# A hybrid decoder trunk with a routed mixture of experts: tables and rows in rings of three, loops of three experts, and scaled rows stored chunk by chunk

### Which function is being tuned?

```python
def hier_moe(h, wg, bg, we, be, w_gu, w_down):
    t = h.reshape(-1, D)
    ...
    w = p_grp * top_p / jnp.sum(top_p, axis=-1, keepdims=True)
    eid = grp[:, None] * EXPERTS_PER_GROUP + top_i
    gates = jnp.sum(jax.nn.one_hot(eid, N_EXPERTS, dtype=jnp.float32) * w[..., None], axis=1)

    def expert(acc, inp):
        wgu, wd, g = inp
        a, u = jnp.split(t @ wgu, 2, axis=-1)
        y = (jax.nn.silu(a) * u) @ wd
        return acc + g[:, None].astype(y.dtype) * y, None

    out, _ = lax.scan(expert, jnp.zeros_like(t), (w_gu, w_down, gates.T))
    return out.reshape(Bsz, S, D)
```

### What was edited?

Dispatch tables, gate tables and gathered rows each get three buffers, one per expert of a loop's turn. VectorE builds the first three dispatch tables at once and then one table of 64 elements per partition in every step; GpSimd builds the gate table of one expert in a single operation of 256 elements per partition, in place of eight operations of 96 for three experts. TensorE, VectorE, ScalarE and GpSimd loop nine times over three experts, with five unrolled behind the loop. ScalarE stores the scaled rows `XN` chunk by chunk: it reads `H` with a step of four elements and writes runs of 128; the gather, which read with a step of four, reads 256 neighbouring elements. The gate and slot tables lose their padding of four columns and the two memsets for it. The loop on SyncE and the order of the steps on TensorE stay.

```diff
-GATED = TB * LANES
-SW = 36
-        XE = [WK1[:, i * KC * CAP:(i + 1) * KC * CAP].rearrange("p (j q s) -> p j q s", j=2, q=LANES) for i in range(2)]
-        LR = WK1[:, 2 * KC * CAP:2 * KC * CAP + YL]
-        GD = WK3[:, 0:2 * TB * GRP * P].rearrange("p (b t e c) -> p b t e c", b=2, t=TB, e=GRP)
-        PD = WK4[:, 0:2 * TB * GRP * CAP].rearrange("p (b t e c) -> p b t e c", b=2, t=TB, e=GRP)
+        XE = [WK1[:, i * KC * CAP:(i + 1) * KC * CAP].rearrange("p (j q s) -> p j q s", j=2, q=LANES) for i in range(GRP)]
+        LR = WK1[:, GRP * KC * CAP:GRP * KC * CAP + YL]
+        GD = WK3[:, 0:GRP * TB * P].rearrange("p (e t c) -> p e t c", e=GRP, t=TB)
+        PD = WK4[:, 0:GRP * TB * CAP].rearrange("p (e t c) -> p e t c", e=GRP, t=TB)
...
-            def build_gates(es, buf, e, n, count):
+            def build_gates(es, buf, e, count):
                 pool.wait_ge(es.dispatch_built, count)
-                for t in range(TB):
-                    for lane in range(LANES):
-                        gp.tensor_tensor(GD[:, buf, t, 0:n, lane * CAP:(lane + 1) * CAP], PD[:, buf, t, 0:n, :],
-                                         gate[:, t, bass.ds(e, n)].unsqueeze(2).to_broadcast([P, n, CAP]),
-                                         ALU.mult).then_inc(es.gates_built, 1)
+                gp.tensor_tensor(GD[:, buf].rearrange("p t (q c) -> p t q c", q=LANES),
+                                 PD[:, buf].unsqueeze(2).to_broadcast([P, TB, LANES, CAP]),
+                                 gate[:, :, bass.ds(e, 1)].unsqueeze(3).to_broadcast([P, TB, LANES, CAP]),
+                                 ALU.mult).then_inc(es.gates_built, 1)
...
-                build_gates(es, 0, 0, GRP, 1)
-                build_gates(es, 1, GRP, GRP, 2)
-                with pool.Fori(0, 4) as it:
-                    for b in range(2):
-                        pool.wait_ge(ss.turned, it * 6 + (3 * b + 3))
-                        build_gates(es, b, it * 6 + (6 + 3 * b), GRP, it * 2 + (b + 3))
-                pool.wait_ge(ss.turned, 27)
-                build_gates(es, 0, 30, GRP, 11)
+                for e in range(GRP):
+                    build_gates(es, e, e, e + 1)
+                with pool.Fori(0, 9) as it:
+                    for j in range(GRP):
+                        pool.wait_ge(ss.turned, it * GRP + (j + 1))
+                        build_gates(es, j, it * GRP + (GRP + j), it * GRP + (GRP + j + 1))
...
             def gather(ss, pd, count):
-                        x = XN[:, t, :].rearrange("c (i p k) -> c i k p", i=2, k=4)[:, q // 2, 2 * (q % 2):2 * (q % 2) + 2, :]
-                        last = mm(PS[CAP * q:CAP * (q + 1), B_XG, 0:YL].rearrange("c (k p) -> c k p", k=2), pd[:, t], x,
+                        last = mm(PS[CAP * q:CAP * (q + 1), B_XG, 0:YL], pd[:, t], XN[:, t, q * YL:(q + 1) * YL],
                                   start=(t == 0), stop=(t == TB - 1), tile_position=(0, CAP * q))
...
-                with pe.Fori(0, 4) as it:
-                    for j6 in range(6):
-                        step(j6, it * 6 + j6, it * 2 + j6 // 3)
-                for e in range(24, NE):
-                    step(e % 6, e, e // 3, last=(e == NE - 1), next2=(e + 2 < NE))
+                with pe.Fori(0, 9) as it:
+                    for j in range(GRP):
+                        step(j, it * GRP + j, it)
+                for e in range(27, NE):
+                    step(e % GRP, e, e // GRP, last=(e == NE - 1), next2=(e + 2 < NE))
...
                 def scale(t):
                     act.wait_ge(block_rstd, TB * l + t + 1)
-                    af(XN[:, t, :], H[:, t, :], ACT.Identity, scale=rstd[:, t:t + 1]).then_inc(rows_scaled, 1)
+                    af(XN[:, t, :].rearrange("c (i k p) -> c i k p", i=2, k=4), H[:, t, :].rearrange("c (i p k) -> c i k p", i=2, k=4),
+                       ACT.Identity, scale=rstd[:, t:t + 1]).then_inc(rows_scaled, 1)
...
                 def build_dispatch(es_, buf, e, n):
-                    nc.vector.tensor_tensor(PD[:, buf, :, 0:n, :],
+                    nc.vector.tensor_tensor(PD[:, buf:buf + n].rearrange("p e t c -> p t e c"),
                                             slot[:, :, bass.ds(e, n)].unsqueeze(3).to_broadcast([P, TB, n, CAP]),
                                             slot_iota[:].unsqueeze(1).unsqueeze(1).to_broadcast([P, TB, n, CAP]),
-                                            ALU.is_equal).then_inc(es_.dispatch_built, 1)
+                                            ALU.is_equal).then_inc(es_.dispatch_built, n)
...
-                def step(j6, e, third, last=False, next2=True, next_tables=True):
+                def step(j, e, last=False, next2=True, next3=True):
                     take_turned(e + 1)
                     if not last:
                         times_up(e + 2)
                     if next2:
-                        take_gathered(j6 % 2, e + 3)
-                    if j6 % 3 == 0 and next_tables:
-                        dve.wait_ge(es.gates_built, third * GATED + GATED)
-                        build_dispatch(es, (j6 // 3) % 2, e + 6, GRP)
+                        take_gathered((j + 2) % GRP, e + 3)
+                    if next3:
+                        dve.wait_ge(es.gates_built, e + 1)
+                        build_dispatch(es, j, e + GRP, 1)
```

More of the change, by code:

```diff
@@ L163, in by_block @@
             return r.rearrange("p (t g) j -> p t g j", t=TB)
-        gate = WK1[:, 1536:1536 + TB * SW].rearrange("p (t n) -> p t n", t=TB)
-        slot = WK2[:, 1536:1536 + TB * SW].rearrange("p (t n) -> p t n", t=TB)
+        gate = WK1[:, 1536:1536 + TB * NE].rearrange("p (t n) -> p t n", t=TB)
+        slot = WK2[:, 1536:1536 + TB * NE].rearrange("p (t n) -> p t n", t=TB)
         XTw = XT[:, :, :].rearrange("p a b -> p (a b)")
@@ L519, in expert_layer @@
                 pool.wait_ge(gates_ready, l + 1)
-                build_gates(es, 0, 0, GRP, 1)
-                build_gates(es, 1, GRP, GRP, 2)
-                with pool.Fori(0, 4) as it:
-                    for b in range(2):
-                        pool.wait_ge(ss.turned, it * 6 + (3 * b + 3))
-                        build_gates(es, b, it * 6 + (6 + 3 * b), GRP, it * 2 + (b + 3))
-                pool.wait_ge(ss.turned, 27)
-                build_gates(es, 0, 30, GRP, 11)
+                for e in range(GRP):
[4 more added lines that the diff above has]
+                        build_gates(es, j, it * GRP + (GRP + j), it * GRP + (GRP + j + 1))
+                for e in range(30, NE):
+                    pool.wait_ge(ss.turned, e - GRP + 1)
+                    build_gates(es, e % GRP, e, e + 1)
                 with pool.If(most > CAP):
@@ L530, in expert_layer @@
                         with pool.Fori(0, NE) as e:
-                            build_gates(xs, 0, e, 1, r * NE + e + 1)
+                            build_gates(xs, 0, e, r * NE + e + 1)
                     pool.wait_ge(xs.combined, (ROUNDS - 1) * NE + 1)
@@ L861, in expert_layer, with fetch, begin, step @@
                 pe.wait_ge(rows_scaled, TB * (l + 1))
[L863 to L873, removed]
+                def fetch(j, e):
+                    pe.wait_ge(es.dispatch_built, e + 1)
+                    gather(ss, PD[:, j], e)
+                def begin(j, e, third, between=None):
+                    s0, s1 = unit_slot(l, j, 0), unit_slot(l, j, 1)
+                    up(ss, XE[j], rows(s0), rows(s1), (landed[s0], unit_count(l, j, 0, third)),
+                       (landed[s1], unit_count(l, j, 1, third)), e + 1, between)
+                def step(j, e, third, last=False, next2=True):
+                    turn(es, ss, GD[:, j], e + 1)
                     if next2:
-                        fetch((j6 + 2) % 6, e + 2, third + (2 if j6 % 3 else 1))
-                    s2 = unit_slot(l, j6, 2)
-                    down(ss, rows(s2), (landed[s2], unit_count(l, j6, 2, third)), e + 1)
+                        fetch((j + 2) % GRP, e + 2)
+                    s2 = unit_slot(l, j, 2)
+                    down(ss, rows(s2), (landed[s2], unit_count(l, j, 2, third)), e + 1)
                     if not last:
-                        begin((j6 + 1) % 6, e + 1, third + (1 if j6 % 3 == 2 else 0))
+                        begin((j + 1) % GRP, e + 1, third + (1 if j == GRP - 1 else 0))
                     if next2:
@@ L882, in step @@
                     combine(es, ss, e + 1)
-                pe.wait_ge(es.dispatch_built, 1)
-                gather(ss, PD[:, 0, :, 0, :], 0)
+                fetch(0, 0)
                 turn_rows(ss, 1)
-                begin(0, 0, 0, lambda: fetch(1, 1, 1))
+                begin(0, 0, 0, lambda: fetch(1, 1))
                 turn_rows(ss, 2)
@@ L905, in expert_layer @@
                             pe.wait_ge(xs.dispatch_built, n + 1)
-                            gather(ss, PD[:, 0, :, 0, :], NE + n)
+                            gather(ss, PD[:, 0], NE + n)
                             turn_rows(ss, NE + n + 1)
```

(22 more changed lines are left out.)

### What did one profiled run look like?

The page is one execution under the profiler, slowest core; times in us unless marked ns, Lnnn a source line. Parts: engine busy times, 40 slices in busy tenths (PEclk is TensorE's granted clock), DMA queues, the critical chain, the costliest instruction groups (busy, mean ns, idle before and its releaser), DMA issues.

```text
span 1214.2 us, 23345 instructions
## 1 busy us (share of the span) xinstructions
PE 954.9 (79%) x10257; PEld 551.4 (45%) x10257; DVE 293.4 (24%) x627; ACT 217.6 (18%) x462; POOL 95.0 (8%) x250
## 2 busy tenths in 40 slices
PE   7999998968758757667669999898777676677674
PEld 6978654433323323333339977453333333333332
DVE  3487522100101110110027874211011011011001
ACT  3564121100000000000017653110000000000001
POOL 1020201100000000000000011100000000000000
PEclk9999799988979879998979999898998989988988
DMA  9624658999999999999996538899999999999996
GB/s 342 194 81 187 289 202 366 427 425 426 427 427 425 427 426 425 429 427 426 426 384 247 185 138 330 338 428 427 428 429 428 430 428 428 429 429 426 427 426 267
DMA packets 50664, 444.82 MB, mean 366 GB/s; under 512 B 8794, under 2 KB 8980, under 8 KB 26004
## 3 DMA queue, kind: packets, MB, share of 16 engines
q1 hardware_dynamic: 50580, 443.54, 88.1%
HBM read 442.48 MB, written 1.05 MB: 365 GB/s over the span
## 4 chain that ended last, share of the span: by engine, by line
DMA 59%; PE 34%; DVE 3%; issue 2%; ACT 1%; POOL 0%; SPq 0%; POOLq 0%; DVEq 0%; ACTq 0%
DMA ring<-in_expert_w_gu_dram 59%; PE PS L647 13%; PE PS L806 7%; PE PS L589 2%; PE PS L788 2%; PE PS L824 2%; PE PS L680 1%; PE PS L836 1%; PE PS L738 1%; PE PS L603 1%; PE PS L747 1%; PE PS L581 0%; DVE ring L369 0%; PE PS L795 0%; PE PS L719 0%
## 5 line engine op out<-in xcount | busy, mean ns | idle before, releaser
L806 PE MATMUL PS<-ring,WK 128*32 128x256 f32 x4096 | 285.8, 428 | 186.2 <-DMA ring<-in_expert_w_gu_dram 185.0
L806 PEld LDWEIGHTS PS<-ring,WK 128*32 128x32 f32 x4096 | 142.7, 120 | 316.9 <-DMA ring<-in_expert_w_gu_dram 182.6
L1597 DVE TENSOR_TENSOR WK<-WK,PS 128x128 f32<-128x128 f32 x64 | 18.4, 288 | 693.3 <-ACT WK L1241 693.3
L788 PE MATMUL PS<-XN,WK 128*32 128x256 f32 x1024 | 131.3, 629 | 14.0 <-issue 14.0
L824 PE MATMUL PS<-ring,WK 128*32 128x256 f32 x2048 | 128.0, 386 | 1.2 <-DMA ring<-in_expert_w_down_dram 1.2
L505 POOL TENSOR_TENSOR WK<-WK 128x96 f32<-128x96 f32 x176 | 54.8, 349 | 697.0 <-PE PS L816 675.7
L824 PEld LDWEIGHTS PS<-ring,WK 128*32 128x32 f32 x2048 | 71.2, 115 | 70.9 <-issue 37.6
L836 PE MATMUL PS<-XT,WK 32*128 32x256 f32 x1024 | 96.9, 450 | 6.7 <-ACT XT L1245 1.0
L1241 ACT ACTIVATE WK<-PS 128x128 f32<-128x128 f32 x64 | 17.8, 278 | 433.6 <-PE PS L806 433.5
L1237 ACT COPY WK<-PS 128x256 f32<-128x256 f32 x64 | 23.8, 373 | 288.1 <-PE PS L788 288.1
L1426 DVE TENSOR_TENSOR ring_rounded<-ring,ring_rounded 128x2048 fp32r<-128x2048 f32 x26 | 60.4, 2334 | 40.3 <-ACT ring_rounded L1141 40.1
(11 more groups left out here) (230 smaller groups left out, 794.6 us busy)
## 6 DMA issues: line engine op xcount, KB each, us to landing
ring<-in_expert_w_gu_dram SPq DMA_DIRECT2D x128, 2048.0 KB, 41.2
ring<-in_expert_w_down_dram SPq DMA_DIRECT2D x64, 2048.0 KB, 39.4
ring<-in_a_w_in_dram SPq DMA_DIRECT2D x8, 2048.0 KB, 15.2
ring<-in_w_kv_dram SPq DMA_DIRECT2D x4, 2048.0 KB, 21.4
ring<-in_a_w_out_dram SPq DMA_DIRECT2D x2, 2048.0 KB, 7.9
ring<-in_b_w_q_dram SPq DMA_DIRECT2D x2, 2048.0 KB, 31.7
ring<-in_b_w_out_dram SPq DMA_DIRECT2D x2, 2048.0 KB, 8.3
H<-in_x_dram SPq DMA_DIRECT2D x2, 512.0 KB, 4.1
```

The lines of the kernel that those rows point to most:

```text
L788: last = mm(PS[CAP * q:CAP * (q + 1), B_XG, 0:YL].rearrange("c (k p) -> c k p", k=2), pd[:, t], x, start=(t == 0), stop=(t == TB - 1), til ...
L806: last = mm(PS[CAP * q:CAP * (q + 1), B_GU, 0:2 * FL].rearrange("p (a f) -> p a f", a=2), xe[:, k % 2, k // 2, :], cw[:, :, q, :], start=( ...
```

### What were the times without the change?

| | |
|---|---|
| time, median of 3 | 1215.56 us (1211.68 to 1219.3) |
| profiled execution | 1215.93 us, span 1214.2 us |
| PE busy | 954.9 us (79%) |
| DVE / ACT / POOL busy | 293.4 / 217.6 / 95.0 us |
| DMA | 444.82 MB, mean 366 GB/s |
| chain that ended last | DMA 59%, PE 34%, DVE 3%, issue 2% |
| gathers (L788) | 1024 matmuls, 131.3 us busy, mean 629 ns |
| up (L806) | 4096 matmuls, 285.8 us busy, mean 428 ns |
| down (L824) | 2048 matmuls, 128.0 us busy, mean 386 ns |
| gate tables (L505, POOL) | 176 operations of 96 elements, 54.8 us busy, mean 349 ns |

### Did it help?

The kernel now needs 0.82% less time.

The kernel after takes 1205.88 us (median of 19 runs, 1203.75 to 1210.12) against 1215.52 us, a ratio of 0.9918 with a 95% interval of 0.9907 to 0.993: 8.5 to 11.3 us faster. The forecast was 1213.5 us with a range of 1208 to 1221.

What follows compares the result with a forecast made beforehand. The prediction took the weight stream to bound the kernel where the change acts, with only the first gather of each layer saving time: 1215.6 - 2.1 = 1213.5 us, range 1208 to 1221.

Steps and rivals of the forecast that it cites:

- the loop turns every three experts, and each turn costs 10 us of issue: TensorE's expert loop: three experts cost 3 x 8.2 + 10 = 35 us against 44 us of stream, so it stays hidden.
- The stream is full, so what happens inside the loop is hidden: Expert loop, 230 to 318 us: DMA full at 426 GB/s; faster TensorE, VectorE or GpSimd only waits longer for weights.
- The term of 2.1 us for the gather at the start of each layer: First gather of each layer's experts, ahead of the first freed slot: the faster gather saves 2 x 1.05 us.
- The mechanism ahead of it: All 64 gathers: contiguous reads save some 65 us of TensorE time, nearly all off the path.
- the sum had 0.87: One gather of 16 matmuls at 54 ns each: 0.87 us in place of 1.93, about 1.05 us less.
- two times 1.05 us: One saving of 1.05 us at the first gather of each of the two layers.
- That their work is off the path: ScalarE's strided read is done before the gather is asked for, and the tables are off the path; no saving counted.
- The strongest way to slower: Turns of the expert loop: TensorE's stops grow past the margin, 1.5 us over in each of 16 turns, about 1238 us.

### Why was the prediction wrong?

**The cause of the gain.** TensorE's loop of three experts needs no code loaded while it turns, and the weight stream, which bounds the experts, no longer shares its DMA engines with code. With only TensorE's loop put back to six experts the ratio went from 0.9918 to 1.0017 of the kernel before, about 12 us, the whole gain and a little more. In the profiles the code queue (q8 instruction) goes from 73 packets to 33 and back to 73, and by the steps between landings the weights of the two layers come late by 8 us in all in the kernel before and by nothing after the change. The eight profiles, with either layout and whatever the other engines' loops, line up by the packets of code in the stretch from the first freed slot (SyncE's first issue into it) to the landing of the last up weights (the end of TensorE's wait for them):

| TensorE's loop, layer | code packets in the stretch | stretch, us |
|---|---|---|
| of three, both layers (2 profiles) | 7 | 425.1 to 425.3 |
| of six, second layer (5 profiles) | 13 or 14 | 426.4 to 426.9 |
| written out, both layers (1 profile) | 32 | 429.6 and 429.7 |
| of six, first layer (5 profiles) | 41 | 432.5 to 432.7 |

Each further packet goes with 0.18 to 0.22 us. The loop written out has no stops, so at its 0.18 us the stops can own at most about 1.4 of the 7.4 us that the loop of six loses in the first layer; this is an estimate from the table. The stretches hold 9 of the 12 us. Some 2 us more lie between the last up weights of the first layer and the first gather of the second, 137.8 and 138.5 us with the loop of three against 139.4 to 141.3 us in the six other profiles; what makes them is open. The loop of three by itself in the kernel before, with its two buffers of rows, was not run.

**The step that failed: "the loop turns every three experts, and each turn costs 10 us of issue".** I had read the three stops of TensorE (5.9 and 4.1 us each) as the price of a turn, multiplied it by more turns, and found it hidden behind the weights. They were not the price of a turn but of loading its code again: with three experts per turn there is no such stop at all. The kernel before showed it already. These are its waits of TensorE from 770 to 1200 us, where the same loop of six turns over the experts of the second layer:

```profile
PE PS L806 <- DMA ring<-in_expert_w_gu_dram: 103.8, 51, 3.9
PE PS L824 <- DMA ring<-in_expert_w_down_dram: 0.8, 1, 0.8
```

There is no stop for issue among them, and from 860 to 1040 us no packet of code. I also asked of them only whether TensorE could make up for the time. It could; the cost was on the other side, in the stream. TensorE needs 264 matmuls and weight loads for an expert, so 1584 for six and 792 for three, besides its waits; a code packet is 16.4 KB (1.20 MB in 73). The Trainium skill (Runtime: NRT & Kernel Launch, Instruction fetch mechanics) says that TensorE holds 128 KiB of code, 2048 instructions, and refills it in blocks of 16 KiB through DMA. The trace agrees with the block: 16.4 KB. By that size both loop bodies would fit: written out, the code came at 19 packets from 250 to 516 us, the time of 18 experts, so six experts are an estimated six to seven blocks of the eight that 128 KiB hold. The loop of three turned without a packet, and so did the loop of six in the second layer. In the first layer the loop of six loaded nine packets per turn, more than its own length; there the trace does not agree, and what parts the two layers is open. The same section says that the fetch is mostly hidden and that kernels prefer full unrolling where possible. Here the measurement decides otherwise: with its 32 experts written out TensorE had no stop for issue from 220 to 620 us nor from 770 to 1200 us, but 50 packets more were loaded than with the loop of three, the weights landed late by 9.1 us in the two layers, and the time was 1.0015 of the kernel before, the whole gain lost.

**"The stream is full, so what happens inside the loop is hidden".** That the stream bounds was right, and that it was full too: 426 GB/s from 230 to 318 us before. But full of what? From 250 to 570 us it carried 135.86 MB of weights and 31 packets of code, after the change 137.12 MB and none. The difference of 1% is easily passed over in a rate of 426 against 429 GB/s and adds up to 7.4 us in the first layer. The way to see it is the landing times: 14.69 us per expert, with a step 1.4 us too long five times. Forty packets cost 8 to 9 us, about 0.2 us each, though they are only 0.66 MB, which at 428 GB/s would be 1.5 us. A packet of code takes about 1 us of a single DMA engine (0.6% of 16 engines in 320 us for 31 packets), and about eight packets went with each late landing. My reading, argued and not shown, is that the packets hold up some engines more than others and a unit waits for the last of them. One figure points to it: in the first layer's stretch of the table the kernel before moved 182.88 MB of weights and the kernel after 181.16 MB, so by the time the last up unit had landed, 1.7 MB more of what lies behind it had been moved already. How the packets are spread over the engines isn't shown.

**The term of 2.1 us for the gather at the start of each layer.** The mechanism ahead of it was right: gathers became faster by 61 us in all (65 were forecast; a gather took 1.07 us where the sum had 0.87), and 62 us more of waiting for weights took their place. Of the two times 1.05 us, one came and one did not. In the second layer the first gather took 1.07 us in place of 2.00:

```profile
762.61 2.00 PE L788 MATMUL PS<-XN,WK 128*32 128x256 f32 x16 [0.77 <-issue]
```

```profile
756.02 1.07 PE L785 MATMUL PS<-XN,WK 128*32 128x256 f32 x16 [0.84 <-issue]
```

and the first half up began 2.58 us behind its start in place of 3.76. In the first layer the gather gained nothing, and the first slot was freed 7.20 us after its start against 5.66 in the kernel before. What I had not counted is the clock. In both kernels TensorE was nearly idle from 182 to 184 us while the router ran (busy for 0.27 us before and 0.51 us after), but the granted clock stayed at 1.00 in the kernel before and fell to 0.50, that is 1.2 GHz, in the kernel after. First the kernel before, then the kernel after (length, PE, PEld, DVE, ACT, POOL busy, clock, DMA share, GB/s):

```profile
186.00:188.00 2.00, 0.93 (x10) 0.36 (x10) 0.63 (x3) 0.37 (x1) 0.00 (x0) 1.00 0.72 307
```

```profile
186.00:188.00 2.00, 1.52 (x14) 0.45 (x6) 0.01 (x1) 0.37 (x1) 0.00 (x0) 0.50 0.99 426
188.00:190.00 2.00, 1.41 (x14) 0.60 (x16) 1.42 (x7) 0.00 (x0) 0.04 (x1) 0.50 0.06 25
```

and the first gather and the first half up of the first layer, before and after:

```profile
184.31 2.00 PE L788 MATMUL PS<-XN,WK 128*32 128x256 f32 x16 [0.77 <-issue]
187.81 1.93 PE L806 MATMUL PS<-ring,WK 128*32 128x256 f32 x32 [0.59 <-DVE WK L1608]
```

```profile
185.11 1.93 PE L785 MATMUL PS<-XN,WK 128*32 128x256 f32 x16 [0.84 <-issue]
...
188.80 3.28 PE L803 MATMUL PS<-ring,WK 128*32 128x256 f32 x32 [0.59 <-DVE WK L1603]
```

At half clock the contiguous gather takes 1.93 us, about as long as the strided one, and the half up takes 3.28 us in place of 1.93. The first layer's half up took 1.93 us in all three profiles with the strided gather and 3.28 to 3.46 us in all five with the contiguous one, so the layout may itself have a part in it; that isn't shown. In the time nothing of the term was left: with the layout alone the kernel got 0.3% slower, and with all of the change but the layout it took 1205.78 us, as fast as the whole change at 1205.88 us.

**ScalarE and GpSimd.** That their work is off the path held: ScalarE's scaling grew from 1.15 to 2.15 us an instruction and the gate tables shrank from 54.8 to 39.2 us in all, and with the old scaling and gather put back the time stayed at 1205.78 us.

**The strongest way to slower** (TensorE's stops growing until the stream waits, about 1238 us) didn't come about: there are no stops left.

### What carries over to other kernels?

Where a stream of weights bounds the kernel, look at the instruction queue of the profile inside the loop: code loaded in every turn, or once in a long unrolled stretch, takes its time from the stream, some 0.2 us per packet of 16 KB here, even when no engine waits for it. Choose the loop body so that this queue is silent, and look in each place where the loop runs, since the same loop loaded code in one layer and none in the other; then check by the landing times of equal units, since a rate in GB/s hardly shows such a loss. Here the stops for issue at a loop's turn came with a body that was loaded again (5.9 and 4.1 us each); turns without a packet had none.

### What did the runs show of the hardware?

- A gather with a step of four elements (16 bytes) takes 2.00 us for 16 matmuls at full clock and 2.05 us where the granted clock was 0.53 to 0.62 (with the old layout in the kernel after); the contiguous one takes 1.07 us at full clock and 1.93 us at about half. So the strided one is held by the step of its reads, and the clock hardly changes it. ScalarE with the same step takes 2.15 us for 1024 elements per partition in place of 1.15. The Trainium skill (SBUF — State Buffer, in its note on cachelines) says that each access which crosses to a new line of 16 bytes pays a penalty; both engines agree here, with a factor of nearly two.
- TensorE's loop of six experts loaded nine code packets per turn in the first layer (250 to 516 us) and none from 860 to 1040 us in the second.
